# Narrow weight tiles stored packed in the first pass and loaded packed in the second, with column-tiled small matmuls and earlier outputs

**Profile.** One profiled execution on the slowest core, in us unless ns is written; L12 is line 12 of the kernel. 1 busy time (PEld: TensorE's weight loads), 2 busy tenths in 40 slices (PEclk: granted clock), 3 DMA queues, 4 the chain that ended last, 5 costly groups with the idle time before them and its releaser, 6 DMA issues.

```text
span 2366.8 us, 24805 instructions
## 1 busy us (share of the span) xinstructions
PE 2149.2 (91%) x8876; PEld 1475.5 (62%) x8876; DVE 1494.7 (63%) x3434; ACT 572.2 (24%) x1582; POOL 903.5 (38%) x772
## 2 busy tenths in 40 slices
PE   8999999999999989999999999898544899999995
PEld 7778778846868856676688657657423644444442
DVE  1033221202437769999688967868999987666666
ACT  2242221102212122433122122112976600000000
POOL 0000000000004436777444556425665367555553
PEclk9999999999999997999999999899876999999998
DMA  6633344444347998999999999879998699999997
GB/s 192 183 108 114 118 151 145 158 142 147 128 147 287 338 337 304 356 390 391 332 363 359 361 376 377 322 253 329 332 362 298 220 400 404 410 409 409 409 408 294
DMA packets 296683, 684.33 MB, mean 289 GB/s; under 512 B 21232, under 2 KB 133872, under 8 KB 296304
## 3 DMA queue, kind: packets, MB, share of 16 engines
q0 software_dynamic: 110592, 402.70, 44.7%
q1 hardware_dynamic: 180192, 267.59, 32.8%
q10 hardware_dynamic: 5776, 12.45, 1.4%
HBM read 680.58 MB, written 2.10 MB: 288 GB/s over the span
## 4 chain that ended last, share of the span: by engine, by line
PE 45%; DVE 25%; DMA 18%; POOL 6%; issue 3%; ACT 2%; ACTq 0%; DVEq 0%; POOLq 0%
PE bank L666 33%; PE wide L666 11%; DVE SLOT L1958 10%; DMA SLOT<-in_peer_v,EI 9%; DMA SLOT<-in_peer_u,EI 7%; POOL SLOT L2558 6%; DVE ACC L1974 3%; DMA W<-in_w_in 1%; DVE X L1974 1%; DVE OH L1857 1%; DVE EX L1862 1%; DVE T L1682 1%; PE bank L698 1%; DVE H L1884 0%; DVE SCORED L1800 0%
## 5 line engine op out<-in xcount | busy, mean ns | idle before, releaser
L2558 POOL DMA_INDIRECT SLOT<-in_peer_u,EI x512 | 607.9, 1187 | 1213.4 <-DVE EI L1871 748.8
L666 PE MATMUL bank<-HT,W 128*128 128x256 f32 x3104 | 708.4, 387 | 9.3 <-DVE HT L1301 3.5
L666 PEld LDWEIGHTS bank<-HT,W 128*128 128x128 f32 x3104 | 596.4, 194 | 99.7 <-issue 7.6
L2558 POOL DMA_INDIRECT SLOT<-in_peer_v,EI x256 | 295.4, 1154 | 227.5 <-DVE X L1974 103.0
L1958 DVE CUSTOM_DVE_ANT_0 SLOT<-SLOT,H 128x1024 f32<-128x1024 f32 x256 | 303.8, 1222 | 33.7 <-DMA SLOT<-in_peer_u,EI 33.3
L666 PE MATMUL bank<-H,SPREAD 128*128 128x512 f32 x680 | 307.0, 602 | 10.5 <-DMA H<-in_peer_v 10.4
L666 PEld LDWEIGHTS bank<-H,SPREAD 128*128 128x128 f32 x680 | 126.4, 191 | 185.5 <-issue 137.1
L1974 DVE SCALAR_TENSOR_TENSOR X<-SLOT,AA,X 128x1024 f32<-128x1024 f32 x128 | 164.5, 1285 | 85.0 <-DMA SLOT<-in_peer_v,EI 83.6
L666 PE MATMUL wide<-HT,W 128*128 128x256 f32 (+1 forms) x928 | 215.3, 387 | 1.9 <-DVE Y L1422 1.0
L666 PEld LDWEIGHTS wide<-HT,W 128*128 128x128 f32 (+1 forms) x928 | 176.8, 192 | 30.4 <-issue 2.7
L1958 DVE CUSTOM_DVE_ANT_0 SLOT<-SLOT,ACC 128x1024 f32<-128x1024 f32 x128 | 154.8, 1223 | 58.5 <-DMA SLOT<-in_peer_u,EI 58.2
(11 more groups left out here) (432 smaller groups left out, 2500.3 us busy)
## 6 DMA issues: line engine op xcount, KB each, us to landing
W<-in_w_in SPq DMA_DIRECT2D x68, 1024.0 KB, 8.0
W<-in_w_up SPq DMA_DIRECT2D x44, 1024.0 KB, 6.0
H<-in_peer_v SPq DMA_DIRECT2D x85, 512.0 KB, 6.8
JK<-in_peer_v SPq DMA_DIRECT2D x43, 512.0 KB, 6.8
W<-in_w_down SPq DMA_DIRECT2D x20, 1024.0 KB, 5.8
W<-in_peer_wq SPq DMA_DIRECT2D x16, 1024.0 KB, 5.7
W<-in_w_o SPq DMA_DIRECT2D x8, 1024.0 KB, 8.4
W<-in_w_out SPq DMA_DIRECT2D x8, 1024.0 KB, 6.2
```

The source lines that it names most:

```text
L666: return e.matmul(out, lhsT, rhs, start=start, stop=stop)
L2558: e.indirect_dma_start(out=SLOT_OF[s], out_offset=None, in_=a["peer_v_2"] if i >= P else a["peer_u_2"], in_offset=bass.IndirectOffsetOnAxi ...
```

**Starting point.**

- median of 3 runs: 2371.44 us (2367.68 to 2374.55)
- profiled execution, its span: 2368.65 us, 2366.8 us
- PE busy: 2149.2 us (91%)
- DVE, ACT, POOL busy: 1494.7, 572.2, 903.5 us (63, 24, 38%)
- chain that ended last: PE 45%, DVE 25%, DMA 18%, POOL 6%
- DMA queues: gathers 402.70 MB, 44.7% of 16 engines; SyncE's and other loads 267.59 MB, 32.8%
- W<-in_w_in, 1 MB each: 68 loads, median 8.0 us from issue to landing

**Task.**

```python
def first_block(x, ...):
    proj = rms_norm(x, norm1_g) @ w_in + b_in      # q, k, v of three attentions, forget logits fa, gates
    y_a = fox_attention(qa, ka, va, fa)            # c = cumsum(log_sigmoid(fa)) enters the logits
    y_b = dilated_attention(qb, kb, vb)
    y_c = nsa_attention(qc, kc_, vc_, ...)         # compress_blocks: gelu(flat @ w1) @ w2, 31 blocks of 32x64
    x = x + (g0 * (y_a @ w_pa) + g1 * (y_b @ w_pb) + g2 * (y_c @ w_pc)) @ w_o
    return rms_norm(x + conv_ffn(rms_norm(x, norm2_g), w_up, conv_w, conv_b, w_down), final_g)

def second_block(x, ...):
    x = x + concat(short_conv_mixer(...), hgrn2_mixer(...)) @ w_out_2
    return rmsnorm(x + peer_ffn(rmsnorm(x, norm_ffn_2)), norm_f_2)

def peer_ffn(x):                                   # per token 8 heads x 16 experts of 16384
    u = jnp.take(peer_u_2, eb, axis=0)
    a = gelu(einsum('td,thkd->thk', x, u))
    v = jnp.take(peer_v_2, eb, axis=0)
    return einsum('thk,thkd->td', gates * a, v)
```

**Modification.** In the first pass GpSimd stores every tile between 128 and 256 columns wide, except the four of the compressor's first layer, from its ring buffer to a DRAM buffer of the kernel's own (50 tiles). A ring buffer is loaded anew only when its store has landed as well. In the second pass SyncE loads these tiles from that buffer, 2,048 or fewer adjacent words per partition. Tiles now lie in the ring at their own width.

Beside it: the compressor's first layer and the forget columns are computed in four column fourths of TensorE's array (partial sums on 32 output partitions each, added by a matmul with a stack of identities); the forget columns are loaded once. The scores on compressed keys alternate between the two row halves. The first key copy of the mixer waits for an earlier step. Five expert steps of the first pass go from before the second pass into it. The sums of blocks 1 and 2 are added, normalized and written between the last seven jobs, each with columns of its own for the root.

```diff
-    tiles = [(cut(w_in, c0, n), 256) for _, c0, n in FEAT1]
+    tiles = [(cut(w_in, c0, n), n) for _, c0, n in FEAT1]
...
-            LEAD.append(len(steps))
+            LEAD.append(len(steps) - (0 if g else 5))
...
-        steps += jobs[2] + [("out", t, 0, 3.0) for t in DENSE]
+        steps += jobs[2][:-7] + [("sums", DENSE[0], 0, 1.4)] + jobs[2][-7:-5] + [("sums", DENSE[1], 0, 1.4)]
+        steps += jobs[2][-5:-3] + [("out", DENSE[0], 0, 1.4)] + jobs[2][-3:-2] + [("out", DENSE[1], 0, 1.4)]
+        steps += jobs[2][-2:]
...
+        kept = [i for i in range(per) if 128 <= tiles[i][1] <= 256 and i not in hidden]
+        packed = nc.dram_tensor("packed_weights", (len(kept), P, 2048), F32, kind="Internal").ap()
...
+            def forget(g):
+
+                pb, _ = take(("quarters", g), (a_proj, ("quarters", g)))
+                w.wait_ge(*d_set["stack"])
+                w.wait_ge(*fa_in["fa"])
+                for c in range(8):
+                    q = c % 4
+                    k = e.matmul(pb[q * 32:q * 32 + 32, 0:T], FAW[:, 4 * c:4 * c + 32], HT[:, c, :], start=c < 4,
+                                 stop=c >= 4)
+                k.then_inc(*p_proj.mark("quarters", g))
+                state["spent"] += 2 * 4 * T / 2400.0
...
                     for c in range(16):
-                        k = mm(pb[0:2 * nb, 0:256], FB[:, kv, c, :], halves[c // 8][1][:, c % 8, :], c == 0, c == 15)
+                        q = c % 4
+                        k = e.matmul(pb[q * 32:q * 32 + 32, 0:256], FB[:, kv, c, :], halves[c // 8][1][:, c % 8, :],
+                                     start=c < 4, stop=c >= 12)
+                    state["spent"] += 4 * 4 * 256 / 2400.0
...
                 def keys(h):
-                    catch_up("st", g, h, 3)
+                    if h:
+                        catch_up("st", g, h, 3)
+                    else:
+                        catch_up("f", g, 2, 0)
...
         def gpsimd(e, real):
             w = Waits(e, real)
+            for n, i in enumerate(kept):
+                w.wait_ge(*w_in[i % RING]["w", i])
+                e.dma_start(packed[n, :, 0:prod(packed_view(i).shape[1:])], packed_view(i)).then_inc(
+                    *w_kept[i % RING].mark("kept", i))
...
+                    if i - RING in kept:
+                        w.wait_ge(*w_kept[i % RING]["kept", i - RING])
+                (src, k, _, n), = parts
+                if i >= per and i - per in kept:
+                    e.dma_start(packed_view(i), packed[kept.index(i - per), :, 0:k * n]).then_inc(
+                        *w_in[i % RING].mark("w", i))
+                else:
+                    e.dma_start(tile_view(i), src).then_inc(*w_in[i % RING].mark("w", i))
```

More of the change, by code:

```diff
@@ L42 @@
          ("kb", KB, 256), ("kb", KB + 256, 128), ("qc", QC, 256), ("qc", QC + 256, 128),
-         ("ksl", KSL, 128), ("kwn", KWN, 128), ("fa", FA, 4)]
+         ("ksl", KSL, 128), ("kwn", KWN, 128)]
+FA_AT = 16
 TOK1 = [(VA, 256, 0), (VB, 256, 256), (VB + 256, 128, 512), (VSL, 128, 640), (VWN, 146, 768)]
@@ L126, in weight_tiles @@
     w_in, w_in2 = a["w_in"], a["w_in_2"]
-    tiles = [(cut(w_in, c0, n), 256) for _, c0, n in FEAT1]
+    tiles = [(cut(w_in, c0, n), n) for _, c0, n in FEAT1]
     hidden = [a["cmp_k_w1"], a["cmp_v_w1"]]
     for q, (c0, n, _) in enumerate(TOK1):
-        tiles.append((cut(w_in, c0, n), 256))
+        tiles.append((cut(w_in, c0, n), n))
         if q in HIDDEN_AFTER:
@@ L358, in build @@
         IDENT, IOTA, EPS, LESS = FIX[:, 0:128], FIX[:, 128:256], FIX[:, 256:257], FIX[:, 257:258]
+        STACK = buf("STACK", 32)
+        FAW = buf("FAW", 64)
         SS = buf("SS", 32)
@@ L514, in build @@
         NORMED = [H2[:, 0, :], H2[:, 1, :], wide[:, :], ACC[0]]
+        LAST = buf("LAST", D, at=ring_at + 6 * P)
+        ROOT_AT = (12, 16, 20, 12)
         SUM = [ACC[0], ACC[1], X[:, 0, :], X[:, 1, :]]
@@ L532, in build @@
         w_in = [signal(f"w_in{s}", 16) for s in range(RING)]
+        w_kept = [signal(f"w_kept{s}", 16) for s in range(RING)]
         slot_in = [signal(f"slot_in{s}", 16) for s in range(13)]
@@ L536, in build @@
         cw_in, ct_in, fg_in = signal("cw_in", 16), signal("ct_in", 16), signal("fg_in", 16)
+        fa_in = signal("fa_in", 16)
         nf_in, mix_in, gain_in = signal("nf_in", 16), signal("mixcon_in", 16), signal("gain_in", 16)
@@ L542, in build @@
         tiles = weight_tiles(a) * NG
+        per = len(tiles) // NG
+        first = len(FEAT1)
+        hidden = (first + 1, first + 2, first + 5, first + 6)
+        kept = [i for i in range(per) if 128 <= tiles[i][1] <= 256 and i not in hidden]
+        packed = nc.dram_tensor("packed_weights", (len(kept), P, 2048), F32, kind="Internal").ap()
         bank_of = {}
@@ L557, in tile_view, with packed_view @@
         def tile_view(i):
-            return ring[i % RING].rearrange("p (c n) -> p c n", n=tiles[i][1])
+            return packed_view(i).rearrange("p (c n) -> p c n", n=tiles[i][1])
+        def packed_view(i):
+            (_, k, _, n), = tiles[i][0]
+            return ring[i % RING][:, 0:k * n]
         def number(t, i):
@@ L715, in project @@
                     i, wv = tile()
-                    for j in range((n + P - 1) // P):
-                        feature(p_proj, ("feat", g, f), wv, j, min(n, P), (a_proj, ("feat", g, f)))
+                    for j in range(n // P):
+                        if f == FA_AT:
+                            forget(g)
+                        feature(p_proj, ("feat", g, f), wv, j, P, (a_proj, ("feat", g, f)))
                         f += 1
                     last_use(i, p_proj, "feat", g, f - 1)
+                pb, _ = take(("feat", g, f), (a_proj, ("feat", g, f)))
+                w.wait_ge(*a_proj["quarters", g])
+                mm(pb[0:4, 0:T], STACK[:, 0:4], FW[g][:, 0, :], True, True).then_inc(*p_proj.mark("feat", g, f))
                 w.wait_ge(*d_set["sel"])
@@ L734, in compressed @@
                 ntot = c0 + nb
-                FB = FBF[g].rearrange("p (a b c) -> p a b c", a=2, b=16)[:, :, :, 0:2 * nb]
+                FB = FBF[g].rearrange("p (a b c) -> p a b c", a=2, b=16)
                 def turned(kv):
@@ L741, in turned @@
                     for m in range(2):
-                        k = e.transpose(pb[:, m * 32:m * 32 + 2 * nb], HB[g][kv][0:2 * nb, m * P:(m + 1) * P],
-                                        IDENT[0:2 * nb, 0:2 * nb])
+                        k = mm(pb[:, m * 32:m * 32 + 32], HB[g][kv][:, m * P:(m + 1) * P], STACK, True, True)
                     k.then_inc(*p_cmp.mark("hidt", g, kv))
@@ L775, in compressed @@
                 w.wait_ge(*a_proj["feat", g, 14])
[L776 to L780, removed]
+                both = [take(("ce", g, par), (d_cmp, ("ce", g, par)))[0] for par in range(2)]
+                w.wait_ge(*d_cmp["kct", g, 1])
+                for i in range(GB):
+                    for hh in range(3):
+                        for par in range(2):
                             q = (2 * hh + par) // 3
-                            k = mm(pb[:, (i * 3 + hh) * 32:(i * 3 + hh) * 32 + ntot],
+                            k = mm(both[par][:, (i * 3 + hh) * 32:(i * 3 + hh) * 32 + ntot],
                                    QF[par * 64:par * 64 + 64, 5 + hh, i * P:(i + 1) * P],
                                    KCT[par * 64:par * 64 + 64, q * 31:q * 31 + ntot], True, True)
-                    k.then_inc(*p_cmp.mark("ce", g, par))
+                            if (i, hh) == (GB - 1, 2):
+                                k.then_inc(*p_cmp.mark("ce", g, par))
+                for par in range(2):
                     yield
@@ L1321, in blocks @@
                 w.wait_ge(*a_proj["feat", g, 1])
+                if nb < 16:
+                    e.memset(FBF[g].rearrange("p (n c) -> p n c", c=32)[:, :, 2 * nb:32], 0.0).then_inc(
+                        *d_cmp.mark("fz", g))
                 for kv in range(2):
@@ L1393, in compressed @@
                     e.tensor_reduce(cs, ce[:, :, 0:ntot], AX, ALU.max).then_inc(*d_cmp.mark("cx", g, par))
+                for par in range(2):
+                    ce, cs = CE[g][:, par, :, :], CS[:, par, :]
+                    cm = CM[g][:, par, :].rearrange("p (i c) -> p i c", c=32)
                     yield
@@ L1902, in out @@
             def out(t):
+                n = ROOT_AT[t]
                 w.wait_ge(*a_exp["ms", t])
-                e.reciprocal(SS[:, 14:15], SS[:, 13:14]).then_inc(*d_exp.mark("rs", t))
+                e.reciprocal(SS[:, n + 2:n + 3], SS[:, n + 1:n + 2]).then_inc(*d_exp.mark("rs", t))
                 w.wait_ge(*d_exp["rs", t])
                 w.wait_ge(*nf_in["nf"])
-                e.scalar_tensor_tensor(SUM[t], SUM[t], SS[:, 14:15], NF, ALU.mult, ALU.mult).then_inc(
+                e.scalar_tensor_tensor(SUM[t], SUM[t], SS[:, n + 2:n + 3], NF, ALU.mult, ALU.mult).then_inc(
                     *d_exp.mark("out", t))
@@ L1924, in expert @@
                     halves(t)
```

(53 more changed lines are left out.)

**Outcome.** Run time stayed within half a per cent, down by 0.23%.

The changed kernel takes 2366.66 us, the median of 20 runs (2355.30 to 2371.59), against 2370.17 us for the kernel before in 20 runs (2364.01 to 2378.78). The ratio is 0.9977, with a 95% interval of 0.9966 to 0.9988: a gain of 3.5 us by the medians and of about 5 us by the ratio, where 24 were forecast. One of the six executions of the experiment with stores and old loads took 5275.28 us, and its ratio is taken without that slow run.

A forecast was written before the change was run, and what follows sets the result against it. TensorE was taken to bound the first pass, DMA shared by gathers and weights to weigh on the second, row transfers to bound the last 500 us. 2 + 15 + 7 = 24 us off 2371.4 gave 2347 us, range 2322 to 2366.

The forecast's parts named there:

- The step that failed: Second pass: 47 MB of weights in wide pieces save 37 us of full engines; 15 us return, shorter matmuls included.
- The shorter matmuls of the second pass: Second pass: column fourths shorten the matmuls; counted together with the wide loads in a gain of 15 us.
- The first pass: First pass: stores nearly fill the DMA engines and cost what the fourths give, leaving a gain of 2 us.
- The rival of the prediction: First pass: sixteen narrow tiles each wait about 2 us for stores, 32 against some 18, 2385 us; chance of slower 0.07.
- The end: Behind the last job: two outputs and a table load leave the path, moved vector work eats some, 7 us stay.
- its two terms outside the second pass: First pass and end of the kernel: gains of 2 us and 7 us.
- The price of the four column fourths: Compressor's 32 matmuls per pass, 12.4 us: fourths side by side save about 9 us per pass, about 11 with forget columns.

The follow-up runs named there:

- the experiment with stores and old loads: Changed kernel keeping its stores, but the second pass loads every weight from its own tensor again; 2357.42 us, ratio 0.9936 to the kernel before.

**Why the prediction was wrong.**

The main cause: loading the weights in long pieces in the second pass slows the kernel by about 10 us, and the stores that it needs cost about 5 us more. Without the stores and the wide loads the rest of the change took 2351.77 us, a ratio of 0.9915 to the kernel before; with the stores alone 0.9936; with both, as the change is, 0.9977. With the wide loads cut into 1,024-byte pieces from the same buffer the kernel took 2357.07 us, with 4,096-byte pieces 2367.35 us. These runs show that it is the length of the pieces. That the long pieces do it by delaying the expert gathers on which VectorE waits is read from the traces: gathers of `u` issued from 1340 to 1450 us landed in a median of 9.2 us with pieces of 1,024 bytes, loaded from either place, and in 10.8 and 11.0 us with pieces of 4,096 and 8,192 bytes.

- The step that failed: 37 us of DMA time were to be saved in the second pass, of which 15 us, with the shorter matmuls there, were to come back. The saving in the engines is real but smaller: the share of SyncE's queue fell from 27.8 to 25.7% from 700 to 1130 us and from 37.9 to 35.1% from 1130 to 1600 us, 22 us in all (0.021 x 430 + 0.028 x 470). Its sign on the time was wrong. The prediction took two pieces of weight loads on the chain, 32 us, for time that faster loads give back. But a transfer stands on the chain from issue to landing, and in the whole second pass TensorE had waited for w_in only 4.9 us, at most 2.1 us at a time. The one that was short of data was VectorE, whose waits for gathers of `u` rose from 33.3 to 48.7 us between 700 and 1870 us, while the tiles landed sooner (w_in took a median of 16.4 us from 1130 to 1600 us, the packed tiles 8.0 us). The weights got ahead of a transfer that was needed more.
- The shorter matmuls of the second pass gave next to nothing there. Without stores, wide loads and the new placement of the expert jobs, the lead over the kernel before is 8.1 us when the first expert query of the first pass is copied (702.0 against 693.9 us) and 8.6 us at the last spread matmul from FROM_B (1866.9 against 1858.3 us), which lies behind the second pass.
Two measurements leave the cause open: 4,096 bytes cost as much as 8,192, and from 1340 to 1450 us the gathers lost more than SyncE's loads gained when the wide loads were put in (27.1 to 25.0 MB and 14.5 to 15.1 MB).
- The first pass: a gain of 2 us was forecast, since stores fill the DMA engines. The engines did fill, to 0.92 from 60 to 120 us, but two errors cancelled in that sum: 14 MB at 409 GB/s would be 34 us, 0.57 of the stretch and not 0.3, and only 6.87 MB were stored there, whose packets took 0.28 of the engines. The gain was larger than forecast. At the first expert query five profiles with stores lie 4.7 to 10.2 us ahead of the kernel before (697.3 to 691.8 against 702.0 us), and two without them 7.7 and 8.1 us.
- The rival of the prediction, that stores hold the ring buffers: SyncE did wait 33.0 us for stores to land in the first 120 us, but TensorE has only one idle stretch there that the kernel without stores lacks, 1.86 us ahead of the compressor's second matrix, for which the profile names no releaser. The 5 us of the stores are the difference of two ratios whose intervals overlap, and where they are lost is not shown. A part may lie at the first gathers, which GpSimd issues behind all stores: from the first expert query to the first gather go by 32.4 us in each of the three kernels without stores and 32.7 to 35.5 us in the five with them.
- The end: 7 us were forecast for the outputs between the last jobs. Behind the last job the time shrank by the 9.7 us that the prediction counted, from 12.75 us (2350.89 to 2363.64) to 3.02 us (2358.84 to 2361.86), but the vector work that moved ate more of it than was allowed for. From the last spread matmul from FROM_B, behind which all kernels have the same 236 gathers left, to the end of the span go by 499.9 us before, 496.2 us after and 494.4 to 495.6 us in the six other kernels that were run. So about 4 to 5 us came, and this term was too large by 2 or 3 us. The outputs were not put back alone.
- The step that was missing: the placement of the expert jobs. With the five steps ahead of the second pass and the fourths charged as full matmuls again, the kernel took 2374.00 us, 7 us more than the change. That it is worth as much without the packing (2358.92 against 2351.77 us) shows that it is a gain of its own, and not one that the packing brought. Which of its two edits brings it wasn't tried.

So the measured 5 us are about 20 us of gain less 15 us for the packing. Of the 20 us the placement brings 7; the other 13 are, by the traces, about 8 in the first pass and 4 to 5 at the end. That the total gain stayed above zero is no merit of the forecast: its two terms outside the second pass give 9 us where 13 were measured, and the 7 us of the placement were not in it. The price of the four column fourths came out near what was forecast: one of the compressor's two matrices took 7.09 us before and 1.93 us after on TensorE in the first pass, 10.3 us for both where about 9 were forecast.

**What to carry to other kernels.**

Before a transfer is made faster, ask who waits for whom on the engines that move it. Here the consumer of the load waited 5 us in 1,170, so there was little to give, and with nearly full DMA engines (0.95 from 1340 to 1450 us) the faster loads came with later gathers. Short pieces can be the right choice for a stream that has slack: with pieces of 1,024 bytes the kernel was 10 us faster than with 4,096. When a change bundles several parts, take them out one at a time: here one part with a loss of 15 us hid 20 us of gain.

**What was not expected.**

Pieces of 1,024 bytes gave a ratio of 0.9935, and pieces of 4,096 and of 8,192 bytes 0.9982 and 0.9977: the whole loss sets in between 1,024 and 4,096 bytes, and from there to 8,192 bytes no more is seen. Why is open.

The four column fourths run side by side. The view in order of time shows one matrix of the compressor on TensorE, before and after:

```profile
85.12 7.09 PE L666 MATMUL bank<-W,FB 128*30 128x256 f32 x32
```

```profile
84.08 1.93 PE L788 MATMUL bank<-W,FB 128*32 128x256 f32 x32
```

That is 3.7 times as fast, and agrees with the Trainium skill, "TensorEngine Tiling (Array Packing)", section "Overview", which gives up to 4 times for a dimension of at most 32. TensorE then reaches a stretch with little to do earlier, and its granted clock falls there. The kernel without stores and wide loads, by stretches of 10 us (the clock is the third number from the end):

```profile
90.00:100.00 10.00, 10.00 (x97) 8.72 (x97) 1.19 (x4) 2.53 (x5) 0.00 (x0) 1.00 0.83 235
100.00:110.00 10.00, 7.26 (x61) 6.94 (x59) 1.32 (x7) 3.99 (x7) 0.00 (x0) 0.93 1.09 353
110.00:120.00 10.00, 10.00 (x34) 7.22 (x33) 1.20 (x7) 1.23 (x4) 0.00 (x0) 0.55 0.27 82
```

After 7.26 us of work in 10 the clock falls to 0.55 of full speed, near the lower of its two levels. Before the change the same stretch was granted 1.00, and the clock fell later and less, to 0.83:

```profile
120.00:130.00 10.00, 9.96 (x50) 7.92 (x51) 3.21 (x17) 2.52 (x6) 0.00 (x0) 0.83 0.52 160
```

The first 16 full matmuls behind the gates show what that costs, before and in the kernel without stores and wide loads:

```profile
122.05 5.41 PE L666 MATMUL bank<-HT,W 128*128 128x256 f32 x16
```

```profile
112.81 6.72 PE L685 MATMUL bank<-HT,W 128*128 128x256 f32 x16
```

So 1.3 us of what the fourths give is lost to the clock. It is the smaller part of a shrinking lead: 12.4 us when the gates of the first pass are taken (118.3 against 105.9 us), 9.2 us at the start of these matmuls, 7.7 us at the first expert query.
